# Two query slabs ahead of the attention scores, high parts ahead of a tanh, and query squares as the moving side

**Profiler page.** The page is one execution under the profiler, slowest core; times in us unless marked ns, Lnnn a source line. Parts: engine busy times, 40 slices in busy tenths (PEclk is TensorE's granted clock), DMA queues, the critical chain, the costliest instruction groups (busy, mean ns, idle before and its releaser), DMA issues.

```text
span 1063.7 us, 19995 instructions
## 1 busy us (share of the span) xinstructions
PE 1046.0 (98%) x8174; PEld 979.7 (92%) x8174; DVE 586.0 (55%) x1108; ACT 563.5 (53%) x892; POOL 677.8 (64%) x359
## 2 busy tenths in 40 slices
PE   8999999999999999999999999999999999999997
PEld 6998999998898999999999989999988979999996
DVE  6789478355656631223358876793648545212334
ACT  8655854434656544444464567544346654444443
POOL 3986749737794457754477958596277644686442
PEclk9999999999999999999999999999999999999999
DMA  7543544624543655555555534445255255555553
GB/s 300 179 159 139 193 135 157 185 89 157 199 161 137 214 187 192 197 196 184 196 179 179 179 128 173 156 159 160 76 201 193 107 179 191 188 195 198 192 187 117
DMA packets 63338, 183.39 MB, mean 172 GB/s; under 512 B 18576, under 2 KB 19088, under 8 KB 63248
## 3 DMA queue, kind: packets, MB, share of 16 engines
q1 hardware_dynamic: 47936, 172.48, 45.8%
q10 hardware_dynamic: 15312, 9.64, 3.4%
HBM read 179.47 MB, written 2.62 MB: 171 GB/s over the span
## 4 chain that ended last, share of the span: by engine, by line
PE 76%; DVE 14%; POOL 2%; issue 2%; ACT 2%; DMA 2%; DVEq 1%; ACTq 0%; SPq 0%; POOLq 0%
PE psum L550 23%; PE psum L552 22%; PE psum L551 22%; DVE sb_conv L2072 2%; DVE sb_region_c L1959 1%; POOL sb_low L447 1%; DVE sb_tiny L2049 1%; DMA sb_x<-x 1%; PE psum L1153 1%; ACT sb_high L437 1%; DVE sb_low L447 1%; DVE sb_m L2132 1%; DVEq L2048 1%; DMA sb_raw<-weights 1%; PE psum L944 1%
## 5 line engine op out<-in xcount | busy, mean ns | idle before, releaser
L447 POOL TENSOR_TENSOR sb_low<-sb_raw,sb_high 128x1024 fp32r<-128x1024 f32 x257 | 619.0, 2429 | 296.9 <-ACT sb_high L437 284.4
L437 ACT ACTIVATE sb_high<-sb_raw 128x1024 fp32r<-128x1024 f32 x322 | 339.7, 1061 | 350.8 <-DMA sb_raw<-weights 313.1
L550 PE MATMUL psum<-sb_h_both,sb_high 128*128 128x256 f32 x1640 | 455.9, 278 | 4.6 <-POOL sb_low L447 2.5
L551 PE MATMUL psum<-sb_h_both,sb_high 128*128 128x256 f32 x1640 | 453.4, 276 | 0.0
L552 PE MATMUL psum<-sb_h_both,sb_low 128*128 128x256 f32 x1640 | 453.3, 276 | 0.0
L550 PEld LDWEIGHTS psum<-sb_h_both,sb_high 128*128 128x128 f32 x1640 | 307.9, 188 | 7.2 <-issue 6.3
L551 PEld LDWEIGHTS psum<-sb_h_both,sb_high 128*128 128x128 f32 x1640 | 308.1, 188 | 0.9
L552 PEld LDWEIGHTS psum<-sb_h_both,sb_low 128*128 128x128 f32 x1640 | 308.1, 188 | 0.0
L447 DVE TENSOR_TENSOR sb_low<-sb_raw,sb_high 128x1024 fp32r<-128x1024 f32 x65 | 87.1, 1340 | 88.9 <-ACT sb_high L437 88.6
L2072 DVE SCALAR_TENSOR_TENSOR sb_conv<-psum,sb_param,sb_conv 128x255 f32<-128x255 f32 (+1 forms) x144 | 58.1, 473 | 35.7 <-ACT sb_conv L1475 35.5
L2370 DVE SCALAR_TENSOR_TENSOR sb_sq<-sb_th,psum 128x512 f32<-128x512 f32 x22 | 15.1, 688 | 105.8 <-ACT sb_th L1683 105.8
(11 more groups left out here) (316 smaller groups left out, 1591.0 us busy)
## 6 DMA issues: line engine op xcount, KB each, us to landing
sb_raw<-weights SPq DMA_DIRECT2D x322, 512.0 KB, 3.3
sb_pre_gain<-pre_gains ACTq DMA_DIRECT2D x6, 512.0 KB, 4.4
sb_post_gain<-post_gains ACTq DMA_DIRECT2D x6, 512.0 KB, 4.5
sb_kx<-mem SPq DMA_DIRECT2D x2, 512.0 KB, 4.3
sb_x<-x SPq DMA_DIRECT2D x1, 1024.0 KB, 10.6
t_dram<-sb_sq ACTq DMA_DIRECT2D x4, 256.0 KB, 3.0
out<-sb_x SPq DMA_DIRECT2D x4, 256.0 KB, 2.1
m_dram<-sb_m ACTq DMA_DIRECT2D x8, 64.0 KB, 3.9
```

Source lines behind the costliest of these rows:

```text
L437: nc.scalar.activation(high(n), raw[n % RAWS], ACT.Copy).then_inc(high_ready, 1)
L447: eng.tensor_tensor(low[k], raw[k], high(n).bitcast(F32), ALU.subtract).then_inc(low_ready[k], 1)
L550: pe.matmul(out, a[0], b[0], start=start, stop=False, **kw)
L551: pe.matmul(out, a[0], b[1], start=False, stop=False, **kw)
```

**Old kernel.**

| what | value |
|---|---|
| time, median of 3 | 1066.37 us (1065.46 to 1066.53) |
| profiled execution: its own time, and its span | 1065.51 us, 1063.7 us |
| TensorE busy | 1046.0 us, 98% of the span |
| VectorE, ScalarE, GpSimd busy | 55%, 53%, 64% |
| chain that ended last | TensorE 76%, VectorE 14%, each other 2% or less |
| granted TensorE clock | full speed in all 40 slices |
| TensorE's slab products waiting for a low part of GpSimd | 2.8 us in all, 3 times, longest 1.4 us |
| ... and for nothing that the profile shows ("issue") | 2.0 us, 2 times, longest 1.0 us |
| first score product of the first layer starts | at 95.41 us |
| stalls inside the scores, first and second layer | 0.22 us, 0.34 us |
| stall after the scores, second layer | 1.01 us |
| stall at the second gate slab, second layer | 1.18 us |

**Reference program.**

```python
def _l2norm(x):
    return x * lax.rsqrt(jnp.sum(x * x, axis=-1, keepdims=True) + EPS)
...
    y_a = _dsa_attention(q, k, v, qi, ki, wi, topk)     # scores, top-64 selection, softmax, values
    qkv = _causal_conv_silu(b_qkv, conv_w)              # 4 taps along the tokens, then silu
    bq, bk, bv = jnp.split(qkv, [B_QK, 2 * B_QK], axis=-1)
    bq = _l2norm(bq.astype(jnp.float32).reshape(B, S, GDN_HEADS, GDN_DK))
    bk = _l2norm(bk.astype(jnp.float32).reshape(B, S, GDN_HEADS, GDN_DK))
    ...
    o_b = _gated_delta_rule(bq, bk, bv, g, beta)
    y_b = _rms_norm(o_b, gdn_norm).reshape(B, S, B_V).astype(h.dtype)
    y = jax.nn.sigmoid(g_a) * y_a + jax.nn.sigmoid(g_b) * y_b
    return y @ w_out
```

**Modification.** Four edits, in both layers. The first two query slabs (bq 0, 1) go ahead of the attention scores, and scores, softmax transposes, key grams and value slabs are given fixed banks. The squared queries are written to a place of their own (eight blocks instead of two that alternate), and are summed once, after the value slabs: eight products of 32 weight columns (a one in one column, picked by sliding a window over a row of constants) with 256 columns of squares moving, each to one of four strips of 32 partitions; ScalarE copies the result and TensorE transposes it back in two pieces ahead of the second query gram. ScalarE makes up to two more high parts ahead of the eleventh tanh. The constants grow by 63 columns.

```diff
@@ TensorE
-                def squares(j):
-                    pe.wait_ge(*act_conv.at(layer, ("sq", j)))
-                    for b in range(2):
-                        for c in range(TILES):
-                            mm = pe.matmul(misc[:, 16 * c + 2 * j + b:16 * c + 2 * j + b + 1],
-                                           sq[:, j % 2, b * S + c * P:b * S + (c + 1) * P], one, start=True, stop=True)
-                    mm.then_inc(pe_gdn.sem, mark(pe_gdn, ("squares", j)))
+                def squares():
+                    pe.wait_ge(*act_conv.at(layer, ("sq", 7)))
+                    o = claim("squares", (act_gdn, "q_sums"), (0,), False)
+                    for r in range(2):
+                        for n in range(BLOCKS):
+                            mm = pe.matmul(o[n * BLOCK:(n + 1) * BLOCK, 0:S], pick_row(r), q_squares[:, 4 * r + n, :], start=(r == 0), stop=(r == 1))
+                    mm.then_inc(pe_gdn.sem, mark(pe_gdn, "squares"))
+
+                def square_sums():
+                    o = claim("ss_q", (dve_gdn, "o_eps"), (2,), False)
+                    pe.wait_ge(*act_gdn.at(layer, "q_sums"))
+                    for c in range(TILES):
+                        tr = pe.transpose(o[:, c * P:(c + 1) * P], q_sums[:, c * P:(c + 1) * P], ident)
+                    tr.then_inc(pe_gdn.sem, mark(pe_gdn, "ss_q"))
                 for i in range(4):
                     wide(("bk", i), h, (dve_conv, ("silu", i)))
+                pe.wait_ge(*act_gdn.at(layer, "e_cum"))
+                for i in range(2):
+                    wide(("bq", i), h, (dve_conv, ("silu", 4 + i)))
                 for c in range(TILES):
...
-                        o = claim(what, (act_att, what))
+                        o = claim(what, (act_att, what), ((5, 6), (0, 1, 2, 5))[c][j:j + 1])
...
-                pe.wait_ge(*act_gdn.at(layer, "e_cum"))
-                for i in range(4):
-                    wide(("bq", i), h, (dve_conv, ("silu", 4 + i)))
+                for i in range(2, 4):
+                    wide(("bq", i), h, (dve_conv, ("silu", 4 + i)), ((6, 0)[i - 2],))
...
-                        o = claim(what, (act_att, what), (j,))
+                        o = claim(what, (act_att, what), ((1, 5, 2, 3)[j],))
...
-                    wide(("bv", i), h, (dve_conv, ("silu", 8 + i)), ((2, 3, 4, 0)[i],))
-                    squares(4 + i)
+                    wide(("bv", i), h, (dve_conv, ("silu", 8 + i)), ((2, 3, 4, 1)[i],))
...
-                            gram("kk", g, 0, ((0, 1, 5, 6)[g],))
+                            gram("kk", g, 0, ((1, 5, 0, 6)[g],))
+                squares()
                 second_half_transposes()
...
                 for g in range(4):
+                    if g == 1:
+                        square_sums()
                     gram("kq", g, 8, beside)
                     wide(("ga", g), h, (act_gate, ("ga", g)), beside)
@@ ScalarE
                 def conv_square(j):
                     act.wait_ge(*dve_conv.at(layer, ("silu", j)))
-                    if j >= 6:
-                        act.wait_ge(*pe_gdn.at(layer, ("squares", j - 2)))
-                    nc.scalar.activation(sq[:, j % 2, :], flat(conv[:, 2 * j:2 * j + 2, :]), ACT.Square)\
+                    nc.scalar.activation(flat(q_squares[:, 2 * j - 8:2 * j - 6, :]), flat(conv[:, 2 * j:2 * j + 2, :]), ACT.Square)\
                         .then_inc(act_conv.sem, act_conv.mark(("sq", j)))
...
+                high_parts(ahead(("bv", 2), 4))
                 conv_tanh(10)
...
                 conv_step(11)
+                copy(q_sums, bank("squares")[:, 0:S], pe_gdn, "squares", act_gdn, "q_sums", 2)
@@ VectorE
-                low_parts(ahead(("squares", 7), 2))
-                dve.wait_ge(*pe_gdn.at(layer, ("squares", 7)))
-                link(V.tensor_scalar(o_eps, ss_psum[:, :, 8:16], 4 * EPS, DH * EPS, ALU.add, ALU.mult), dve_gdn, "o_eps")
+                low_parts(ahead("squares", 2))
...
                 for g in range(4):
                     gram("kq", g, attn, rk)
                     if g == 0:
+                        dve.wait_ge(*pe_gdn.at(layer, "ss_q"))
+                        link(V.tensor_scalar(o_eps.rearrange("p c (r n) -> p c r n", r=2),
+                                             bank("ss_q")[:, 0:S].rearrange("p (c n r) -> p c r n", c=TILES, n=BLOCKS)[:, :, 0:2, :],
+                                             4 * EPS, DH * EPS, ALU.add, ALU.mult), dve_gdn, "o_eps")
```

More of the change, by code:

```diff
@@ L95 @@
 C_AFTER, C_UPTO, C_IDXBIAS = (N_FIRST + n * P for n in range(3))
-N_CONST = C_IDXBIAS + P
+C_PICK = C_IDXBIAS + P
+N_CONST = C_PICK + 2 * BLOCK - 1
 R_CONV, R_MEM, R_GDN, R_DT, R_ALOG = 0, 96, 104, 105, 113
@@ L174, in program @@
         low_t = [sb(f"low_{k}", HALF, F32R, raw_t[k]) for k in range(RAWS)]
+        tiny_t.append(sb("tiny_first", 96))
         for k in range(HIGHS):
@@ L208, in program @@
         mem_high_t = sb("mem_high", D * TILES, F32R, conv_t, 2 * D * TILES)
-        tiny_t.append(sb("tiny_more", 96))
         after_t = sb("after", P, F32R)
@@ L244, in program @@
         idx_bias = const_t[:, C_IDXBIAS:C_IDXBIAS + P]
-        one = const_t[:, C_ONE:C_ONE + 1]
+        pick_row = lambda r: const_t[:, C_PICK + BLOCK - 1 - r:C_PICK + 2 * BLOCK - 1 - r]
         eps_col = const_t[:, C_EPS:C_EPS + 1]
@@ L285, in program @@
         t_diagonal = psum[0:SOLVERS, 5:7, :].rearrange("p b n -> p (b n)")[:, 0::BLOCK + 1]
-        ss_psum = psum[:, 7, 0:32].rearrange("p (c b) -> p c b", c=TILES)
+        q_squares = gates_t[:, 2048:4096].rearrange("p (m t) -> p m t", t=S)
+        q_sums = sq_t[:, 512:512 + S]
         t_tmp = y_t[0:SOLVERS, 1024:1280]
@@ L2413, in constants @@
         c[:, sgn] = np.where(i % d < d // 2, 1.0, -1.0)
-    c[:, C_ONE] = 1.0
+    c[:, C_PICK + BLOCK - 1] = 1.0
     c[:, C_EPS] = EPS
```

**Outcome.** New time over old: 1.0035, so close to no change.

The changed kernel takes 1070.4 us (median of 20 runs, 1066.54 to 1072.2), where the kernel before takes 1066.3 us in 20 runs beside it (1064.96 to 1067.33). The ratio is 1.0035, with a 95% interval of 1.0027 to 1.0043: slower by a third of a per cent, though TensorE has less to do. The profiled execution is the fastest of the 20 (1066.54 us, mean granted clock 0.999); the others have mean clocks from 0.994 to 0.999, and the four over 1071.5 us all have 0.994 or 0.995.

The account below looks back on a forecast made before the run. TensorE, busy for 98% of the span, was taken as the bound. Terms of 0.8 + 2.1 + 1.2 - 0.6 = 3.5 us per layer, 7 us in all, shaded for new waits, gave 1060.0 us, range 1057.2 to 1063.6.

Parts of the forecast that it names:

- Squares: Sums of squared queries: eight 256-column products in four side-by-side strips, 0.9 us plus 0.2 us transposes, replace 3.2 us; gain about 2.1 us per layer.
- gate slab: Second gate slab waits 1.36 us for a low part; two high parts made in ScalarE's idle time gain 1.2 us per layer.
- Slab order: Two query slabs ahead of the scores remove waits of 1.00 and 0.22 us, add about 0.4 us; net 0.8 us per layer.
- The allowance for banks freed late: TensorE runs some 4 us ahead of VectorE's taps and key norms; 0.6 us per layer lost to banks freed late.
- The strongest way to the other side: Strips do not overlap, squares cost 0.6 us more; delayed scores push softmax and taps 3 us per layer; about 1069 us.

**Why the prediction was wrong.**

The prediction was 1060.0 us, faster, with a range of 1057.2 to 1063.6 us; the kernel became slower, 1070.4 us.

**Main cause.** The new slab order. With the order and banks alone put back, and the new squares and early high parts kept, the kernel takes 1059.6 us instead of 1069.9 us: the order costs 10.3 us, more than the 6.1 us that the two other edits gain on the kernel before (1065.7 us). Of the 10.3 us, 6.7 us go away when the small VectorE steps of the key norms go through PSUM and nothing else is changed (1063.2 us). They come from one meeting: a VectorE add of eight numbers per partition takes 2.06 us instead of 0.17 us and ends together with a low part of GpSimd; VectorE's next silu is late by most of that, and TensorE stands 1.55 us at the softmax transposes until the silu has freed a bank. In most executions the granted clock falls as well: its mean is 0.997 or less in 14 of the 20 runs, where none of 19 runs of the kernel before is under 0.998. The other 3.6 us were not taken apart by a run; with the key norms through PSUM TensorE still waits 2.6 us for low parts and 1.6 us for copies in the two mixers.

**Squares and gate slab: right.** The forecast was 2.1 us per layer for the squares (four column strips side by side) and 1.2 us for the gate slab whose high parts now come early, 6.6 us in all. Measured together, without the order: 6.1 us. The eight products take 1.01 us instead of the 0.9 us forecast, the two transposes 0.22 us. The gate slab no longer waits.

**Slab order: this is the step that failed.** The forecast was a net gain of 0.8 us per layer: 1.22 us of waits in and after the scores gone, and 0.4 us lost to a low part at the first query slab. The order alone, on the kernel before, costs 2.8 us. At the scores themselves the gain is only 0.1 to 0.6 us per layer. In the execution of 1066.5 us the first query slab waits 0.65 us, not 0.4, and the slab after the scores still 0.23 us; in the first layer of the three other traces with the new order the query slab does not wait, but the slab after the scores waits 0.93 or 0.94 us for an exponential. And the first value slab now waits 0.99 to 1.04 us in both layers of all four traces, in a place that the prediction had not looked at, where the kernel before has no wait. ScalarE works in program order, and the two query slabs that TensorE had finished ahead of the scores lie behind the exponentials, which now end at 117.8 us instead of 109.4; ScalarE's next high parts come at 122.69 us, and GpSimd, idle for 11.26 us before that, makes the low parts late and then back to back. Moving work ahead on one engine moved it behind on the two engines that feed it.

**The allowance for banks freed late: named, but mis-sized.** The forecast put 0.6 us per layer on banks freed late because VectorE falls behind TensorE. In the first layer TensorE waited 1.55 us at the softmax transposes for VectorE's silu and 0.81 us at the slab behind them for a copy by ScalarE, together close to four times as much, for a reason that no row of the prediction showed. GpSimd was in the middle of a low part when the key norms' add came: 2.06 us for eight numbers per partition. With the old order the same add, at 140.66 us, fell between two low parts and took 0.17 us. With the order alone it came at 141.34 us, as late as in the changed kernel, and took 0.17 us too: GpSimd had ended its low parts at 141.11 us and was idle until 143.64 us. Read from these timelines, the order made the add late, and under that order the faster squares brought GpSimd's next low part forward into it; only both together made them meet. And a late add costs nothing where TensorE has not caught up: in the second layer of the kernel before it took 1.04 us, and no transpose waited.

**The clock: not in the sum at all.** The kernel before ran at full speed in all 40 slices, and the forecast has no term for a fall. In an execution of the changed kernel of 1072.9 us the clock is at half for some 6.8 us in the first layer and 3.4 us in the second (by the granted clock of the stretches), from the stalls on, and the slab that follows them loses 2.9 and 1.6 us, 4.5 us in all; the execution of 1066.5 us has the same stalls at the transposes at full clock. The runs spread over 5.7 us, where those before spread over 2.4 us, and the longer ones have the lower mean clocks: 0.998 or 0.999 in the four under 1068 us, 0.994 or 0.995 in the four over 1071.5 us.

**The strongest way to the other side** was given as strips that do not overlap together with a softmax and taps delayed by 3 us per layer, 1069 us. The strips did overlap; the new order, with what it did to the clock, cost 10.3 us, over 5 us per layer. So it is luck that 1069 us lies close to the measured time.

**What to carry to other kernels.**

When slabs are moved ahead of a stage, price the stage's work on every engine that works in program order, not only on the one that is moved: here ScalarE's high parts and VectorE's taps fell behind the softmax, and TensorE met them later. Two edits that each make TensorE earlier share one slack: here the order alone cost 2.8 us, the other edits alone gained 6.1 us, and all together lost 4.2 us. Where the slack ends, the wait costs its own length and can cost the clock on top: stalls of 2.4 us per layer were followed by another 2.9 and 1.6 us at half clock in one execution. Look for tiny instructions with long durations on VectorE beside a busy GpSimd: here they were waits that the profile counts as busy time.

**What the hardware showed that I had not expected.**

A VectorE add of eight numbers per partition from SBUF to SBUF took 2.06 us and ended 0.03 us after a GpSimd instruction, where the same add with its input in PSUM took 0.17 us in the middle of one. The Trainium skill, page "SBUF — State Buffer", section "SBUF: two separate sides", describes a pair of ports that GpSimd shares with those VectorE instructions that use the pair: whichever starts first keeps it for its whole instruction, and the other is blocked. Both timelines agree: GpSimd's low part had started, at 140.98 us, when the add came at 141.35 us, and the add ended with it; the add that read PSUM was not held up.

The clock can fall although no single wait of TensorE is over 1.61 us: in the execution of 1072.9 us TensorE was busy for 2.61 us of the four from 146 to 150 us, and 1.31 us of the next two, and then ran at half clock. From the first softmax transpose at 147.57 us to the next slab at 152.40 us it had only transposes and waits. The same kernel with nearly the same stalls kept the full clock in its execution of 1066.5 us (2.35 us busy of the same four, 1.20 of the next two), so the traces do not say what decides it; with the 1.55 us wait gone and the 0.81 us wait still there, the mean clock stayed at 0.998 to 1.000 in all ten runs.

Fp32 products of 32 weight columns in four different column strips did run side by side: eight of 256 columns in 1.01 us. One after another they would take 3.6 us, an estimate from the grams (16 records of 128 columns in 1.79 us).
